# Experts' gate and up weights fetched as 1 KB rows, 128 rows apart, with the tokens in natural order

### Which function is being tuned?

```python
def moe_ffn(x, w_router, b_router, w_gate, w_up, w_down):   # 512 tokens, D = 1024, 16 experts of width 256
    xt = x.reshape(B * S, D)
    s = jax.nn.sigmoid((xt @ w_router).astype(jnp.float32))
    biased = s + b_router.astype(jnp.float32)
    grp_score = lax.top_k(biased.reshape(n, 4, 4), 2)[0].sum(-1)
    grp = jnp.argmax(grp_score, axis=-1)                     # each token: one group of 4 experts
    in_grp = (jnp.arange(16) // 4)[None, :] == grp[:, None]
    _, top_e = lax.top_k(jnp.where(in_grp, biased, NEG), 2)  # and 2 of the 4
    ...                                                      # gate: their normalised scores, 0 elsewhere
    h = jax.nn.silu(jnp.einsum('nd,edf->nef', xt, w_gate)) * jnp.einsum('nd,edf->nef', xt, w_up)
    h = h * gate[:, :, None].astype(h.dtype)
    return jnp.einsum('nef,efd->nd', h, w_down).reshape(B, S, D)
```

### What does the change do?

The loads of gate and up take rows p, 128+p, ... instead of 8p to 8p+7, so that one partition's piece of a load is four segments of 1 KB in place of one of 4 KB. The bytes are the same, and so is the place of each slab in the ring. The weight operand of the gathering product and the input of the transposes become 128 contiguous columns in place of 128 columns 8 apart. Nothing else differs.

```diff
@@ moe_slabs
                     units[u][half] = self.W.add(*[
-                        (lambda s, j=j: s[:, 1024 * j:1024 * j + 1024],
+                        (lambda s, j=j: s[:, 1024 * j:1024 * j + 1024].rearrange("p (k w) -> p k w", k=4),
                          lambda name=name, half=half, expert=expert: expert(name)
-                         .rearrange("o (p k) w -> p o (k w)", p=P)[:, 0, 1024 * half:1024 * half + 1024])
+                         .rearrange("o (k p) w -> p (o k) w", p=P)[:, 4 * half:4 * half + 4, :])
                         for j, name in enumerate(("moe_w_gate_2", "moe_w_up_2"))])
@@ moe_stage, gathered
-                        ins = nc.tensor.matmul(ps[:, xbank[k], 256 * a:256 * a + 256], (rh, rl)[a][:, t, :].rearrange("p (q k) -> p k q", k=KD)[:, k, :].bitcast(F32R),
+                        ins = nc.tensor.matmul(ps[:, xbank[k], 256 * a:256 * a + 256], (rh, rl)[a][:, t, k * P:(k + 1) * P].bitcast(F32R),
                                                onehot[:, t].bitcast(F32R), start=(t == 0), stop=(t == TT - 1))
@@ moe_stage, turn_x
-                        x = xb[:, blk % 2, 0:D].rearrange("p (q k) -> p k q", k=KD)[:, 4 * q + k, :]
+                        x = xb[:, blk % 2, P * (4 * q + k):P * (4 * q + k + 1)]
                         ins = nc.tensor.transpose(ps[:, 7, P * k:P * (k + 1)], x, self.ident[:])
```

### What did one profiled run look like?

One profiled execution on the slowest core, in us unless ns is written; L12 is line 12 of the kernel. 1 busy time (PEld: TensorE's weight loads), 2 busy tenths in 40 slices (PEclk: granted clock), 3 DMA queues, 4 the chain that ended last, 5 costly groups with the idle time before them and its releaser, 6 DMA issues. The chain is left out here.

```text
span 2091.6 us, 29667 instructions
## 1 busy us (share of the span) xinstructions
PE 1966.0 (94%) x11902; PEld 1639.4 (78%) x11902; DVE 1304.3 (62%) x1837; ACT 983.2 (47%) x1442; POOL 177.3 (8%) x222
## 2 busy tenths in 40 slices
PE   5998998999999999999998999998998999899996
PEld 5988887989998978687677888877776667788885
DVE  7883544744344333443346899985537773799997
ACT  4442334523222222332345777753115884677774
POOL 3433000100000000000011100010000000300001
PEclk9999998999999999899998999998998999999998
DMA  8433111522232232132142999982631001399994
GB/s 224 100 86 101 61 61 41 134 81 74 88 101 82 100 101 73 58 101 81 41 139 62 373 392 389 391 303 72 161 113 39 22 22 61 106 389 390 390 389 168
DMA packets 163095, 322.25 MB, mean 154 GB/s; under 512 B 33392, under 2 KB 99680, under 8 KB 162960
## 3 DMA queue, kind: packets, MB, share of 16 engines
q1 hardware_dynamic: 146096, 282.52, 39.0%
q0 software_dynamic: 12096, 32.12, 5.2%
q10 hardware_dynamic: 4768, 5.72, 0.8%
HBM read 299.29 MB, written 17.89 MB: 152 GB/s over the span
## 5 line engine op out<-in xcount | busy, mean ns | idle before, releaser
L2465 PE MATMUL ps<-m_ws,m_xbT 128*128 128x512 f32 x1344 | 314.5, 390 | 0.0
L2465 PEld LDWEIGHTS ps<-m_ws,m_xbT 128*128 128x128 f32 x1344 | 251.9, 188 | 52.1
L2665 DVE TENSOR_TENSOR m_ws<-ring,m_ws 128x2048 fp32r<-128x2048 f32 x112 | 255.7, 2288 | 19.2 <-ACT m_ws L2525 17.2
L2525 ACT CAST m_ws<-ring 128x2048 fp32r<-128x2048 f32 x112 | 212.6, 1905 | 33.6 <-PE ps L2434 26.8
L215 DVE TENSOR_TENSOR mx_ws<-ring,mx_ws 128x2048 fp32r<-128x2048 f32 x44 | 102.8, 2335 | 175.2 <-ACT mx_ws L211 175.1
L2434 PE MATMUL ps<-m_ws,m_hT 128*128 128x512 f32 x672 | 167.6, 398 | 0.2
L1610 PE MATMUL ps<-xT_hi,mx_ws 128*128 128x258 f32 (+2 forms) x736 | 164.6, 316 | 0.0
L2434 PEld LDWEIGHTS ps<-m_ws,m_hT 128*128 128x128 f32 x672 | 122.1, 188 | 24.9 <-issue 1.0
L2662 DVE TENSOR_TENSOR m_ws<-ring,m_ws 128x2048 fp32r<-128x2048 f32 x56 | 128.2, 2288 | 15.8 <-ACT m_ws L2523 15.6
L1610 PEld LDWEIGHTS ps<-xT_hi,mx_ws 128*128 128x128 f32 x736 | 121.4, 188 | 9.9
L2523 ACT CAST m_ws<-ring 128x2048 fp32r<-128x2048 f32 x56 | 106.9, 1909 | 41.3 <-PE ps L2465 34.6
(11 more groups left out here) (603 smaller groups left out, 4281.5 us busy)
## 6 DMA issues: line engine op xcount, KB each, us to landing
ring<-in_moe_w_gate SPq DMA_DIRECT2D x112, 512.0 KB, 5.6
ring<-in_moe_w_up SPq DMA_DIRECT2D x112, 512.0 KB, 7.8
ring<-in_moe_w_down SPq DMA_DIRECT2D x56, 1024.0 KB, 8.2
ring<-in_w_up SPq DMA_DIRECT2D x22, 1024.0 KB, 5.1
ring<-in_w_in SPq DMA_DIRECT2D x16, 1024.0 KB, 6.8
ring<-in_gla_w_in SPq DMA_DIRECT2D x12, 1024.0 KB, 5.2
ring<-in_w_down SPq DMA_DIRECT2D x11, 1024.0 KB, 4.9
ring<-in_nsa_w_in SPq DMA_DIRECT2D x10, 1024.0 KB, 9.0
```

Of the source, the lines that this page charges most:

```text
L2465: ins = nc.tensor.matmul(ps[:, it % 2, :], xbT[:, blk % 2, a, 4 * half + k, :].bitcast(F32R), v[b][:, k, :], start=(half == 0 and k == 0 a ...
L2525: nc.scalar.copy(part(q, 0).rearrange("p (k j w) -> p j k w", k=4, j=2), x.rearrange("p (j k w) -> p j k w", k=4, j=2)).then_inc(hi_done, 1)
L2665: ins = V.tensor_tensor(o, x.rearrange("p (j k w) -> p j k w", k=4, j=2), x0, ALU.subtract)
```

### How long did it take before?

| | |
|---|---|
| time, median of 3 | 2097.18 us |
| profiled execution: its time, its span | 2094.03 us, 2091.6 us |
| TensorE matmul busy | 1966.0 us (94%) |
| VectorE busy | 1304.3 us (62%) |
| ScalarE busy | 983.2 us (47%) |
| moved by DMA | 322.25 MB, mean 154 GB/s |
| two of the 40 slices inside the first mixture | PE 9, DMA 9 tenths, 391 and 389 GB/s |
| gate and up loads | 112 each of 512 KB, landing 5.6 and 7.8 us after issue (medians) |
| down loads | 56 of 1024 KB, landing after 8.2 us |

### What did the forecast say?

The mixture was to pass from TensorE to DMA as its limit: about 10.5 us lost to loads, 5.5 regained in the gather, net +5 a mixture, +10 for two, +12 with ring bubbles: 2109 us, range 2086 to 2132.

### Faster or slower?

Run time went up by 0.66%.

The changed kernel takes 2112.38 us, the median of 6 runs (2107.56 to 2117.08), beside 2097.22 us for six runs of the kernel before. The ratio is 1.0066, with a 95% interval of 1.0054 to 1.0077: slower by 0.7%, some 15 us.

The account below looks back on a forecast made before the run.

Parts of the forecast that it names:

- The DMA's unit: Inside a mixture: gate and up 6.03 us at 346 to 350 GB/s, down 2.56, token blocks 0.64, together 9.23 us a unit.
- What of it counts: Per mixture: 0.66 us a unit over 25 units, 16.5 us, less some 6 us, leaves about 10.5 us lost.
- the unit before: Inside a mixture: TensorE, busy without a gap, takes 8.57 us a unit of 40 matmuls.
- the 6 us taken off for slabs lying ready: At a mixture's start: slabs already in ring and split buffers spare some 6 us of the DMA loss, an estimate.
- The gather: Gathering products at a mixture's start: 64 products fall from 0.245 to 0.152 us each, saving about 5.5 us.
- moves the DMA stream forward too and is kept: At the gather: it ends before the third and fourth slab can be split, so its 5.5 us saving stays.
- The net: Both mixtures: about +5 us each, +10 together, +12 with bubbles in the ring.
- The strongest other side: Mixture loads: 1 KB rows nearly as fast as 4 KB, TensorE stays limit, 11 to 15 us gained, 2084 us; faster 0.27.

### Why was the prediction right?

The forecast was 2109 us, slower by 12, and the kernel takes 2112.38, slower by 15. The main cause is the one it named: gate and up arrive in 1 KB packets in place of 4 KB, and inside the mixtures the DMA moves 370 GB/s in place of 390 to 398. A unit of work (one block of 128 tokens through one expert, 3.41 MB) takes 9.1 to 9.2 us in place of 8.6 to 8.7, and the DMA has become the limit. With the new loads alone, and tokens read as before, the kernel took 2113.8 us beside 2098.3; the new reads alone left it at 2098.4. Below, a mixture is measured from its first gathering product to the first product that brings tokens back.

- **The DMA's unit.** The forecast added 2.10 MB at 348 GB/s and 1.31 MB at 410 GB/s, to 9.23 us, which is 369 GB/s. The mixtures showed 370 GB/s. A start-up stage whose loads happened to come in 1 KB rows gave the right price for a stage that did not use them yet.
- **What of it counts.** The forecast took 9.23 us less TensorE's 8.57 for 25 units, less an estimated 6 us for slabs (1 MB pieces of the weights) lying ready, to 10.5 us a mixture. The loads alone lengthened the mixtures by 8.0 and 7.0 us. The term that was mis-sized is the unit before: 8.57 us came from 60 us without a gap, and over 230 us of either mixture it was 8.7 (1057 and 1058 matmuls, 40 a unit). With 8.7 the 25 units give 13 us, and the 6 us taken off for slabs lying ready then fit what was measured; this is an estimate from the same rows.
- **The gather.** Its length was taken right, 15.7 to 10.6 us, 5.1 against 5.5 forecast. The step that failed is that the gain "moves the DMA stream forward too and is kept". In the changed kernel it is worth 2.5 and 1.7 us (mixtures of 262.6 and 262.4 us with it, 265.1 and 264.1 without), and with the old loads nothing in the median. The loss stands at one place. Before, the fourth unit's product started 21.4 us behind the first one's; with the contiguous reads it started 27.0 and 24.4 us behind it with the old loads, and 23.9 and 26.8 us with the new. TensorE has used up the slabs that were ready and stands for 3.8 us, while ScalarE waits for a slab that landed 10 us after its issue, beside 2 MB of scattered tokens. Leaving out the scatter of the gates raised the lowest rate of a 3 us stretch there from 160 to 250 GB/s and brought that kernel from 2098.4 to 2093.9 us; holding both scatters back brought it to 2096.0. So the scatter is a part. By the code, two of the five split buffers, in which weights stand ready for TensorE, hold tokens while the gather runs, so few slabs can be made ready meanwhile; no run tests that rest.
- **The net.** +5 us a mixture was forecast, and 5.5 and 5.3 us measured, in part by luck: the cost of the loads and the gain of the gather were each some 3 us too large, and cancelled.
- **The rest of the 15 us.** The profiled execution is also 3.7 us longer between the mixtures and 2.9 us behind the second, with the same instructions. In twelve other kernels with the same middle part it took 410.5 to 417.6 us, and its length goes with the time that the granted TensorE clock spent at its low level (0.50, that is 1.2 GHz): 31.9 to 35.1 us of low clock in the four executions of 410.5 to 410.7 us, the kernel before among them with 35.1; 39.1 to 39.5 us in those of 413.4 to 415.1, the changed kernel among them with 39.1; 45.9 to 47.2 us in those of 416.2 to 417.6. One execution, with 512-byte loads, falls out of the row (35.6 us and 414.1). Behind an idle time of TensorE the changed kernel has a spell of low clock that the kernel before has not; first before, then after:

```profile
1560.00:1565.00 5.00, 5.00 (x25) 4.41 (x24) 0.00 (x0) 1.67 (x2) 0.00 (x0) 1.00 0.89 260
1565.00:1570.00 5.00, 5.00 (x27) 4.38 (x26) 0.38 (x2) 0.37 (x1) 0.00 (x0) 1.00 0.96 343
...
1560.00:1565.00 5.00, 3.31 (x11) 2.77 (x12) 1.96 (x4) 0.00 (x0) 1.92 (x2) 0.80 0.21 43
1565.00:1570.00 5.00, 5.00 (x22) 4.29 (x21) 0.38 (x2) 1.28 (x1) 0.00 (x0) 0.86 0.57 140
```

  The clock thus carries most of the 3.7 us, as far as a comparison of single executions can tell. Kernels with 2 KB loads fall on either side (410.7 to 416.2 us), so nothing shows that the change causes it. The 2.9 us behind the second mixture appear in no other kernel (26.9 to 27.5 us against 29.9): the last 20 products that bring tokens back took 6.59 us in place of 5.01, at a clock of 0.61 and 0.83 in stretches where it was 1.00 before, behind a wait for VectorE of 1.77 us in place of 0.38.
- **The strongest other side**, that 1 KB rows lying side by side are fetched nearly as fast as 4 KB, fell: with a partition's 4 KB side by side in HBM but written in 1 KB pieces the rate was 370 GB/s and the time 2117.3 us.
- **The gap that misleads.** In the changed kernel TensorE's waits stand before token-block transposes and name the block's load. Issuing these loads three units earlier removed those waits and left 2111.7 us: most of the waiting moved to the next place that depends on the weights. It shows that the weight stream, not the block's load, is the limit.

One fixed and one proportional cost per packet, an estimate from 348 and 410 GB/s over 16 engines, hold the sizes together: 9.5 ns and 37.6 ns a KB. For 512 bytes they gave 2173 us, against 2181 measured. For 2 KB they gave 387 GB/s and a unit of 8.6 us, level with TensorE; TensorE then had no gap and set the pace itself (8.63 us), so there they are not contradicted, but not measured either. The Trainium skill's page "DMA: Bandwidth & Descriptors" (Specifications) puts the least size for full rate at 512 B. This case disagrees: mixtures whose gate and up came in 512 B, 1 KB, 2 KB and 4 KB pieces moved 320, 370, 394 and 392 GB/s, and only in the last two did TensorE, and not the DMA alone, set the pace.

The best version lies between the two kernels: 2 KB pieces and tokens read 2 columns apart take 2090.1 us, 0.37% (0.23 to 0.52%) less than before. Its loads stay level with TensorE, and the gather is as short as with contiguous weights. Neither half does it alone: the 2 KB loads with the old reads took 2094.5 us, the contiguous reads with the old loads 2098.4. Why more of the gather's gain is kept there (the fourth unit comes 23.9 and 23.8 us behind the first) is open.

### What carries over to other kernels?

Before cutting a load into smaller pieces, look whether its stage is near the DMA's limit: find in the same trace a stretch that already moves pieces of the new size with a full queue, and work out the stage's need at that rate; here it gave 369 GB/s, and 370 were measured. Take the pace before from the whole stage too, and not from its best 60 us. A layout rarely has only two forms: a stride of 2 gave the gather's weight loads nearly all that a stride of 1 did (195 and 192 ns), at half the number of packets. And time saved ahead of a stage whose buffers fill during the saved time is not kept by itself; an experiment with that half of the change alone shows it.

### What did the runs show of the hardware?

- TensorE's load of a 128x128 fp32r weight tile took 192 ns contiguous, 195 ns with elements 2 apart and 337 ns with elements 8 apart. The Trainium skill's page "SBUF — State Buffer" (Door 1: The DMA port swizzle) tells of 16-byte lines of which at least two elements must be used for full bandwidth, which for float32 a stride of 2 still does, and names 4 float32 as how far one can stride for free. The weight loads of the gather agree as far as they were run. The weight loads of the f32 transposes do not: 204 ns with columns 2 apart, 191 ns 8 apart, 141 ns contiguous. No run weighs what these cost in time.
- Reading a 128x1024 tile 8 columns apart took ScalarE 2032 ns in place of 1044 for a rounding, and VectorE 2065 ns in place of 1217 for a subtraction.
- The Trainium skill's page "DMA: Bandwidth & Descriptors" (Where 436 GB/s comes from) holds that the HBM side, at about 358 GB/s, binds loads from HBM, and in the same place names a load of 16 MB at 425 GB/s. This case, with one core at work, sides with the second: the kernel before shows 405 to 420 GB/s over many parts of the mixture, and 77.0 of the 82.4 MB moved there are loads of weights from HBM.
- The rate with 4 KB pieces was uneven, 329 to 421 GB/s in the parts of 1170 to 1380 us, and with 2 KB pieces even, 383 to 406, at the same mean (392 and 394). A token block's small load of 2 KB landed after 7.9 us (median) with 4 KB pieces in flight, 7.1 us with 2 KB, 6.9 us with 1 KB and 7.5 us with 512 bytes. That smaller packets let other queues in sooner would explain the first three; it was not tested by itself, and the fourth speaks against it.
- Around the scatters of tokens and gates a stretch of 3 us moved 160 GB/s while the DMA engines were 98% busy; with the gates' stores of 16-byte rows left out, the lowest stretch there moved 250 GB/s at 91%. What made the other packets slow there stays open.
- One execution is a weak witness for a few microseconds: the kernel before spread over 2094.6 to 2102.5 us in 22 runs, and the contiguous reads alone over 2091.2 to 2102.5 in ten.
